# The sample rows' embedding gate and value in four column groups of 256 columns

## The chip, the cores and the metric

## What is computed

One layer of a streaming encoder for 512 prompt rows and 32 sample rows of 1024 features, all in 32-bit floats. After attention comes an expert step (PEER): each row picks 16 experts in each of 8 heads, each expert a row of 1024 numbers `u` and one of 1024 numbers `v` in a table of 16384. Last comes the per-layer input embedding, to which the change belongs:

```
x = x + mla_and_band_attention(rmsnorm(x))
x = x + sum over picks of g * gelu(rmsnorm(x) . u[idx]) * v[idx]
x = x + sigmoid(rmsnorm(x) @ w_ple_gate) * (p @ w_ple_proj)
y = rmsnorm(x)
```

`w_ple_gate` is 1024 x 1024, `w_ple_proj` 256 x 1024.

## The kernel before

Each core owns 64 prompt rows and 4 sample rows (`OS` = 4). Its tile `x_own` has 68 partitions: the sample rows lie on partitions 64 to 67, the slice `sr`. PSUM is one tile `banks` (`ps`) of 8 banks of 512 columns.

The first 220 us are projections and attention. Then the expert stage begins. Its work is cut into 5 units: units 0, 1, 2 and 4 hold 16 picks of 128 row-and-head pairs each, unit 3 holds the sample rows in 4 picks; 68 picks (items 0 to 67) in all. One item is: GpSimd issues an indirect DMA that gathers 128 rows of 8 KB (`u` and `v` side by side) into one of six buffers `expert_rows` (L427); VectorE multiplies the `u` half with the normed rows and sums (L1645, the dot product); ScalarE applies Gelu (L1235); VectorE makes a small diagonal matrix `diag` from it (L1592, the weighing, done after the dot product of the next item); TensorE multiplies it with the `v` half and adds into PSUM bank 0 (L955, or L952 for the sample unit). A buffer is free again once TensorE has used it: GpSimd waits for the semaphore `expert_used` at item i - 5, that is for the use of item i - 6.

The order of work is written out by hand in `schedule()`. Beside items it places routing parts and, in the last unit (items 52 to 67), nine steps of the sample rows, whose expert sums are done by then. Step j runs on each engine after that engine's part of its item; steps 0 to 8 stand at items 53, 54, 56, 57, 59, 61, 63, 64 and 65. Step 0 adds the expert sums to `x_own` (VectorE). Step 1 turns the rows (L807) and multiplies the value (TensorE, through `accumulate`, L133), and takes squares and root (ScalarE). Step 2 scales the turned rows into `hpT_sample` and inverts the root (VectorE). Steps 3 and 4 multiply the two 512-column halves of the gate, 8 blocks of 128 features each (TensorE, L133). Step 5 applies the sigmoid (ScalarE, L1177). Step 6 multiplies gate and value (L1614) and adds to `x_own` (L1618, VectorE). Step 7 takes squares (L1169) and root (L1171, ScalarE), step 8 scales the result into `y_sample` (L1624, VectorE). Gelu, the root and the sigmoid lie in different tables, so ScalarE loads a table (ACT_TABLE_LOAD) at each turn between them.

After item 67 comes the tail for the prompt rows: VectorE adds bank 0 to the rows (L1657), TensorE turns them (L437) and multiplies the gate (L979), then sigmoid, sums, root, scaling (L1678) and the store of the result. In the trace a 32-bit matmul is recorded as two records, so x16 stands for 8 matmuls.

The output projection of the sample rows (L801) and its sum (L1494), and the sigmoid of the attention gates of the sample rows (L1122), already work in four groups of 256 columns with 4 rows on each of four partition ranges.

Of the kernel before, what the change touches and what calls it, by code (L numbers as in the profile page):

```python
# [24 lines left out]
P = 128  # L25
# [104 lines left out]
def accumulate(nc, out, pairs):  # L130
    n = len(pairs)
    for j, (lhs, rhs) in enumerate(pairs):
        last = nc.tensor.matmul(out, lhs, rhs, start=j == 0, stop=j == n - 1)  # L133
    return last

def layer(nc, d):
    with ExitStack() as outer:
        named = {}

        def S(name):
            if name not in named:
                named[name] = outer.enter_context(nc.semaphore(name))
            return named[name]
# [176 lines left out]
        with nc.Block("layer") as block:  # L321
# [109 lines left out]
            def _(pe):  # L431
# [468 lines left out]
                def sample_step(j):  # L900
                    if j == 1:

                        pe.wait_ge(S("sample_summed"), 2)
                        pe.wait_ge(S("score_in"), SAMPLE_UNIT + 1)
                        for c in range(KD):
                            last = sample_turned(ps[:, 7, OS * c:OS * (c + 1)], x[sr, c * P:(c + 1) * P])
                        last.then_inc(S("sample_turned"), 1)
                        pe.wait_ge(S("ple_value_in"), 1)
                        pe.wait_ge(S("qT_in"), PAIRS)
                        for n in range(2):  # L910
                            last = accumulate(nc, ps[sr, 1 + 2 * n, :], [(pT[:, c, sr], ple_proj[:, c, HALF * n:HALF * (n + 1)])
                                                                         for c in range(2)])
                        last.then_inc(S("sample_value_out"), 1)
                    if j in (3, 4):

                        n = j - 3
                        if n == 0:
                            await_panel("ple0")
                        pe.wait_ge(S("sample_hpT_in"), 1)
                        accumulate(nc, ps[sr, 4 + n, :], [(hpTs[:, c, :], ple_gate[n][:, c, :]) for c in range(KD)]  # L920
                                   ).then_inc(S("sample_gate_out"), 1)

                i = 0
                for step in steps:
# [65 lines left out]
            def _(act):  # L990
# [173 lines left out]
                def sample_step(j):  # L1164

                    if j in (1, 7):
                        sums, roots = (43, 44) if j == 1 else (46, 47)
                        act.wait_ge(S("sample_summed"), 2 if j == 1 else 4)
                        done(nc.scalar.activation(y_sample[sr, :], x[sr, :], ACT.Square, accum_out=small[sr, sums:sums + 1]))  # L1169
                        after()  # L1170
                        nc.scalar.activation(small[sr, roots:roots + 1], small[sr, sums:sums + 1], ACT.Sqrt,  # L1171
                                             bias=const[sr, C_EPS:C_EPS + 1], scale=1.0 / D).then_inc(S("sample_rooted"), 1)
                    if j == 5:
                        act.wait_ge(S("sample_inverted"), 1)
                        for n in range(2):
                            act.wait_ge(S("sample_gate_out"), n + 1)
                            nc.scalar.activation(gate_sample[sr, HALF * n:HALF * (n + 1)], ps[sr, 4 + n, :], ACT.Sigmoid,  # L1177
                                                 scale=small[sr, 45:46]).then_inc(S("sample_gate_in"), 1)

                i = 0  # L1180
                for step in steps:
# [81 lines left out]
            def _(dve):  # L1263
# [4 lines left out]
                def done(ins):  # L1268

                    count[0] += 1  # L1270
                    ins.then_inc(S("vector_step"), 1)
# [323 lines left out]
                def sample_step(j):  # L1595
# [6 lines left out]
                    if j == 2:  # L1602
                        dve.wait_ge(S("sample_turned"), 1)
                        tensor_tensor(hpTs[:, :, :], ps[:, 7, 0:KD * OS].rearrange("p (c t) -> p c t", c=KD),
                                      gain[:, G_PLE:G_PLE + KD].unsqueeze(2).to_broadcast([P, KD, OS]), ALU.mult
                                      ).then_inc(S("sample_hpT_in"), 1)
                        dve.wait_ge(S("sample_rooted"), 1)
                        nc.vector.reciprocal(small[sr, 45:46], small[sr, 44:45]).then_inc(S("sample_inverted"), 1)
                    if j == 6:
                        dve.wait_ge(S("sample_value_out"), 1)  # L1610
                        for n in range(2):
                            cols = slice(HALF * n, HALF * (n + 1))
                            dve.wait_ge(S("sample_gate_in"), n + 1)
                            done(tensor_tensor(gate_sample[sr, cols], gate_sample[sr, cols], ps[sr, 1 + 2 * n, :], ALU.mult))  # L1614
                        after()
                        for n in range(2):
                            cols = slice(HALF * n, HALF * (n + 1))
                            tensor_tensor(x[sr, cols], x[sr, cols], gate_sample[sr, cols], ALU.add).then_inc(S("sample_summed"), 1)  # L1618
# [199 lines left out]
```

## Time and profile before

| | us |
|---|---|
| median of 3 runs | 466.91 |
| lowest, highest | 465.12, 474.89 |
| profiled execution | 465.18 |
| its span on the slowest core (core 4) | 463.4 |
| fastest core (core 3) | 452.9 |
| TensorE busy on core 4 | 378.1 |
| VectorE busy | 220.8 |
| ScalarE busy | 125.0 |
| GpSimd busy | 92.3 |
| HBM traffic over the span | 272 GB/s |

All of it but the runs comes from one profiled execution, and the rows below are of its slowest core unless they say otherwise. Times of rows count from the start of the span. The span is a little shorter than the execution's own time, as something lies before the first and behind the last instruction. Busy shares over the whole span mix stages with different limits.

### The profile page before, as it was taken

The numbers are of one execution on the slowest core, as the hardware profiler recorded it, in microseconds if no ns is written. First come the engines' busy times: TensorE is split into PE (matmuls) and PEld (weight loads), VectorE is DVE, ScalarE is ACT, GpSimd is POOL, SyncE is SP. The second block draws the span as 40 slices with busy tenths as digits, with TensorE's granted clock in tenths as the row PEclk, the third lists the DMA queues.
The fourth block names the chain that finished last, engine by engine and source line by source line (L and its number), as shares of the span: only waits on it lengthen the run. The fifth ranks groups of instructions, "written<-read, shape, count | busy, mean of one in ns | idle before, by whom it ended". The sixth has DMA issues, their size and how long they took to land.

```text
span 463.4 us, 5451 instructions; the slowest of 8 cores (452.9 to 463.4 us)
## 1 busy us (share of the span) xinstructions
PE 378.1 (82%) x2092; PEld 177.0 (38%) x2092; DVE 220.8 (48%) x576; ACT 125.0 (27%) x278; POOL 92.3 (20%) x85
## 2 busy tenths in 40 slices
PE   2989999999999999998786777856666667699583
PEld 2979966863354344344342233301110011111132
DVE  1952342010901362247277676677667444644642
ACT  3754051130632232115213112130012000402524
POOL 1600000000000000000523343334444344332100
PEclk9989899999888998989889875875555557789888
DMA  7999414049999687999899999999999999999601
GB/s 196 333 331 320 155 62 122 1 151 326 337 263 299 181 283 273 284 358 339 292 324 337 335 344 340 340 339 327 338 330 344 347 342 347 343 301 334 243 1 23
DMA packets 16929, 126.09 MB, mean 272 GB/s; under 512 B 2652, under 2 KB 3428, under 8 KB 5112
## 3 DMA queue, kind: packets, MB, share of 16 engines
q0 software_dynamic: 9792, 71.31, 45.2%
q1 hardware_dynamic: 7112, 54.44, 36.6%
q8 instruction: 16, 0.26, 0.2%
q14 instruction: 9, 0.07, 0.0%
HBM read 125.11 MB, written 0.88 MB: 272 GB/s over the span
## 4 chain that ended last, share of the span: by engine, by line
PE 49%; DMA 33%; issue 6%; DVE 5%; SPq 4%; ACT 2%; POOL 0%; DVEq 0%; ACTq 0%
DMA expert_rows<-in_uv,idx 25%; PE banks L133 15%; PE banks L955 6%; DMA sel<-in_sel 5%; PE banks L613 4%; SPq L325 3%; DMA expert_rows<-in_uv,idxS 3%; PE banks L437 2%; PE banks L468 2%; PE banks L620 2%; PE banks L583 2%; PE banks L527 2%; PE banks L533 2%; PE banks L529 2%; PE banks L772 2%
## 5 line engine op out<-in xcount | busy, mean ns | idle before, releaser
L955 PE MATMUL banks<-expert_rows,diag 128*64 128x512 f32 x256 | 99.5, 877 | 58.6 <-DVE diag L1592 58.5
L1645 DVE SCALAR_TENSOR_TENSOR expert_rows<-expert_rows,hf_rep 128x1024 f32<-128x1024 f32 x64 | 78.4, 1224 | 69.3 <-DMA expert_rows<-in_uv,idx 69.2
L427 POOL DMA_INDIRECT expert_rows<-in_uv,idx x64 | 76.8, 1200 | 136.8 <-PE banks L955 111.7
L955 PEld LDWEIGHTS banks<-expert_rows,diag 128*64 128x64 f32 x256 | 16.9, 174 | 127.8 <-DVE diag L1592 119.9
L1235 ACT ACTIVATE act<-pre 128x1 f32<-128x1 f32 x68 | 13.6, 202 | 148.6 <-DVE expert_rows L1645 148.4
L418 POOL MEMSET qTS<- 128x576 f32 x1 | 0.6, 578 | 184.5 <-DVE x_own L1494 184.5
L1592 DVE TENSOR_SCALAR diag<-const,act,g 128x64 f32<-128x64 f32 x64 | 19.9, 311 | 3.7 <-ACT act L1235 3.6
L833 PE MATMUL banks<-ring,hfT 128*64 128x256 f32 x128 | 18.3, 423 | 1.2 <-issue 1.0
L613 PE MATMUL banks<-ring,h_tail 128*64 128x512 f32 x64 | 17.2, 660 | 0.0
L444 PE MATMUL banks<-latent_high,h_high 128*128 128x288 f32 x40 | 7.9, 336 | 8.6 <-ACT latent_high L1024 8.6
L833 PEld LDWEIGHTS banks<-ring,hfT 128*64 128x64 f32 x128 | 9.8, 149 | 8.7 <-issue 4.8
L133 PE MATMUL banks<-ring,h_tail 128*68 128x384 f32 (+1 forms) x32 | 13.0, 563 | 0.0
L854 PE MATMUL banks<-ring,hfT_sample 128*32 128x128 f32 x256 | 11.8, 327 | 0.9 <-issue 0.9
L952 PE MATMUL banks<-expert_rows,diag 128*4 128x512 f32 x16 | 9.8, 756 | 2.9 <-DVE diag L1592 2.9
L468 PE MATMUL banks<-h_high,w_low 128*128 128x272 f32 x64 | 10.4, 303 | 1.9 <-DVE w_low L1307 1.9
L854 PEld LDWEIGHTS banks<-ring,hfT_sample 128*32 128x32 f32 x256 | 9.2, 132 | 5.7 <-issue 5.6
L1313 DVE TENSOR_TENSOR bandK<-banks,rstd 128x272 f32<-128x272 f32 x8 | 3.4, 439 | 16.3 <-PE banks L468 13.8
L413 POOL TENSOR_SCALAR h_tail<-h,gain 128x96 f32<-128x96 f32 x8 | 8.8, 1112 | 11.4 <-DMA ring<-in_latent 8.3
L468 PE MATMUL banks<-h_high,w_high 128*128 128x272 f32 x64 | 10.1, 304 | 0.5 <-DVE bandK L1313 0.5
L1235 ACT ACT_TABLE_LOAD x8 | 10.3, 1283 | 0.1
L1371 DVE COPY qlP<-banks 128x256 f32<-128x256 f32 x2 | 0.8, 425 | 19.7 <-PE banks L561 19.7
L444 PEld LDWEIGHTS banks<-latent_high,h_high 128*128 128x128 f32 x40 | 6.9, 230 | 8.6 <-ACT latent_high L1024 8.6
(310 smaller groups left out, 604.9 us busy)
## 6 DMA issues: line engine op xcount, KB each, us to landing
ring<-in_gate SPq DMA_DIRECT2D x4, 2048.0 KB, 18.7
ring<-in_query SPq DMA_DIRECT2D x4, 2048.0 KB, 20.2
ring<-in_out SPq DMA_DIRECT2D x2, 2048.0 KB, 10.7
ring<-in_bk SPq DMA_DIRECT2D x1, 2048.0 KB, 17.4
ring<-in_up SPq DMA_DIRECT2D x1, 2048.0 KB
ring<-in_bv SPq DMA_DIRECT2D x1, 2048.0 KB, 22.4
ring<-in_bq SPq DMA_DIRECT2D x1, 2048.0 KB, 27.3
ring<-in_mla_cache SPq DMA_DIRECT2D x1, 2048.0 KB, 10.0
```

Of the source, the lines that this page charges most:

```text
L133: last = nc.tensor.matmul(out, lhs, rhs, start=j == 0, stop=j == n - 1)
L325: sp.dma_start(tile, d[name]).then_inc(S(sem), 16)
L427: nc.gpsimd.indirect_dma_start(buf[:, i % BUFS, :], None, d["uv"], bass.IndirectOffsetOnAxis(which, 0)).then_inc(S(f"expert_in{i % BUFS}") ...
L444: mm = nc.tensor.matmul(ps[:, 2 + t, 0:LATW], rows[:, c, tokens], weights[:, c, 0:LATW], start=first, stop=last)
L468: mm = nc.tensor.matmul(out, weights[:, c, f], rows[:, c, t], start=first and c == 0, stop=last and c == KD - 1)
L613: last = nc.tensor.matmul(ps[64 * n:64 * n + 64, bank, :], h_tail[:, c, 0:CH], w[n][:, c, :], start=c == 0, stop=c == KD - 1)
L833: last = nc.tensor.matmul(ps[64 * hh:64 * hh + 64, 2, 0:2 * P], hfT[:, c, :], w[:, c, 2 * P * hh:2 * P * (hh + 1)], start=c == 0, stop=c = ...
L854: last = nc.tensor.matmul(ps[32 * a:32 * a + 32, 1, 0:P], hfTs[:, c, :], w[:, c, a * P:(a + 1) * P], start=c == 0, stop=c == KD - 1)
L955: last = nc.tensor.matmul(ps[64 * n:64 * n + 64, 0, :], diag[:, i % 4, :], vector, start=i == 0, stop=i == len(items) - 1)
L1235: nc.scalar.activation(act_[:, i % 4:i % 4 + 1], pre[:, i % 4:i % 4 + 1], ACT.Gelu).then_inc(S("activated"), 1)
L1592: tensor_scalar(diag[:, i % 4, 0:pairs.shape[1]], pairs, act_[:, i % 4:i % 4 + 1], weight, ALU.mult, ALU.mult).then_inc(S("diag_ready"), 1)
L1645: nc.vector.scalar_tensor_tensor(row, row, 1.0, (repS if step[1] == SAMPLE_UNIT else rep)[:, :], ALU.mult, ALU.mult, accum_out=pre[:, i % ...
```

## The change

The weights of the value and gate products of the sample rows have 4 columns (the 4 sample rows), so their results fill 4 partitions. Before, each matmul moved 512 columns and all results landed on partitions 64 to 67: the value in banks 1 and 3, the gate in banks 4 and 5. Now each block of 128 features is multiplied in four matmuls of 256 columns, one for each group of 32 columns of the array, and the results land on partitions 0 to 3, 32 to 35, 64 to 67 and 96 to 99 of one bank: the value in the first half of bank 1, the gate in that of bank 4. Steps 3 and 4 now each take 4 of the 8 feature blocks for all 1024 columns, where before each took all blocks for 512 columns; so the gate is complete only after step 4, and one signal tells of it. The sigmoid (ScalarE) and the product of gate and value (VectorE) each become four instructions of 256 columns, each reading another partition range and writing to partitions 64 to 67. The sigmoid's scale has to lie on the partitions it reads, so the reciprocal of the root is taken four times.

```diff
--- before.py
+++ after.py
@@ -907,18 +907,23 @@
                         last.then_inc(S("sample_turned"), 1)
                         pe.wait_ge(S("ple_value_in"), 1)
                         pe.wait_ge(S("qT_in"), PAIRS)
-                        for n in range(2):
-                            last = accumulate(nc, ps[sr, 1 + 2 * n, :], [(pT[:, c, sr], ple_proj[:, c, HALF * n:HALF * (n + 1)])
-                                                                         for c in range(2)])
+                        for c in range(2):
+                            for a in range(4):
+                                last = nc.tensor.matmul(ps[32 * a:32 * a + OS, 1, 0:2 * P], pT[:, c, sr],
+                                                        ple_proj[:, c, 2 * P * a:2 * P * (a + 1)], start=c == 0, stop=c == 1)
                         last.then_inc(S("sample_value_out"), 1)
                     if j in (3, 4):
 
-                        n = j - 3
-                        if n == 0:
+                        if j == 3:
                             await_panel("ple0")
                         pe.wait_ge(S("sample_hpT_in"), 1)
-                        accumulate(nc, ps[sr, 4 + n, :], [(hpTs[:, c, :], ple_gate[n][:, c, :]) for c in range(KD)]
-                                   ).then_inc(S("sample_gate_out"), 1)
+                        for c in range(4 * (j - 3), 4 * (j - 2)):
+                            for a in range(4):
+                                last = nc.tensor.matmul(ps[32 * a:32 * a + OS, 4, 0:2 * P], hpTs[:, c, :],
+                                                        ple_gate[a // 2][:, c, 2 * P * (a % 2):2 * P * (a % 2 + 1)],
+                                                        start=c == 0, stop=c == KD - 1)
+                        if j == 4:
+                            last.then_inc(S("sample_gate_out"), 1)
 
                 i = 0
                 for step in steps:
@@ -1171,11 +1176,12 @@
                         nc.scalar.activation(small[sr, roots:roots + 1], small[sr, sums:sums + 1], ACT.Sqrt,
                                              bias=const[sr, C_EPS:C_EPS + 1], scale=1.0 / D).then_inc(S("sample_rooted"), 1)
                     if j == 5:
-                        act.wait_ge(S("sample_inverted"), 1)
-                        for n in range(2):
-                            act.wait_ge(S("sample_gate_out"), n + 1)
-                            nc.scalar.activation(gate_sample[sr, HALF * n:HALF * (n + 1)], ps[sr, 4 + n, :], ACT.Sigmoid,
-                                                 scale=small[sr, 45:46]).then_inc(S("sample_gate_in"), 1)
+                        act.wait_ge(S("sample_inverted"), 4)
+                        act.wait_ge(S("sample_gate_out"), 1)
+                        for a in range(4):
+                            r = slice(32 * a, 32 * a + OS)
+                            nc.scalar.activation(gate_sample[sr, 2 * P * a:2 * P * (a + 1)], ps[r, 4, 0:2 * P], ACT.Sigmoid,
+                                                 scale=small[r, 45:46]).then_inc(S("sample_gate_in"), 1)
 
                 i = 0
                 for step in steps:
@@ -1605,13 +1611,14 @@
                                       gain[:, G_PLE:G_PLE + KD].unsqueeze(2).to_broadcast([P, KD, OS]), ALU.mult
                                       ).then_inc(S("sample_hpT_in"), 1)
                         dve.wait_ge(S("sample_rooted"), 1)
-                        nc.vector.reciprocal(small[sr, 45:46], small[sr, 44:45]).then_inc(S("sample_inverted"), 1)
+                        for a in range(4):
+                            nc.vector.reciprocal(small[32 * a:32 * a + OS, 45:46], small[sr, 44:45]).then_inc(S("sample_inverted"), 1)
                     if j == 6:
                         dve.wait_ge(S("sample_value_out"), 1)
-                        for n in range(2):
-                            cols = slice(HALF * n, HALF * (n + 1))
-                            dve.wait_ge(S("sample_gate_in"), n + 1)
-                            done(tensor_tensor(gate_sample[sr, cols], gate_sample[sr, cols], ps[sr, 1 + 2 * n, :], ALU.mult))
+                        for a in range(4):
+                            cols = slice(2 * P * a, 2 * P * (a + 1))
+                            dve.wait_ge(S("sample_gate_in"), a + 1)
+                            done(tensor_tensor(gate_sample[sr, cols], gate_sample[sr, cols], ps[32 * a:32 * a + OS, 1, 0:2 * P], ALU.mult))
                         after()
                         for n in range(2):
                             cols = slice(HALF * n, HALF * (n + 1))
```

## Rows read from the trace of the kernel before

**Rows 1.** the spans and clocks of the cores, the slowest one
```profile
core 4: 463.4 us, clock 0.820
```

**Rows 2.** windows of core 4: busy us (instructions) by engine, granted clock, DMA share, GB/s
```profile
368.00:384.00 16.00, 10.22 (x21) 1.57 (x22) 7.37 (x16) 1.11 (x6) 7.31 (x6) 0.50 1.00 347
411.00:421.00 10.00, 10.00 (x32) 2.22 (x30) 4.68 (x10) 0.61 (x3) 3.09 (x3) 1.00 0.98 323
421.00:430.00 9.00, 9.00 (x28) 1.81 (x26) 3.02 (x8) 2.96 (x5) 2.78 (x2) 1.00 0.96 342
430.00:436.00 6.00, 2.18 (x12) 0.41 (x10) 4.50 (x9) 1.77 (x5) 1.88 (x2) 1.00 0.47 146
436.00:447.00 11.00, 7.94 (x20) 1.31 (x20) 6.10 (x14) 4.49 (x8) 0.00 (x0) 0.69 0.31 128
430.00:432.00 2.00, 1.23 (x8) 0.32 (x6) 0.56 (x2) 1.45 (x3) 1.26 (x2) 1.00 0.21 86
```

**Rows 3.** the chain of waits, core 4: start us, us, engine and line
```profile
405.16 5.47 PE banks L133 x8
...
413.35 6.96 PE banks L133 x16
...
422.18 6.97 PE banks L133 x16
...
447.97 2.74 PE banks L979 x24
...
451.25 4.49 PE banks L979 x40
```

**Rows 4.** TensorE's timeline: picks at full and half clock, core 4; last row core 0
```profile
380.45 1.97 PE L955 MATMUL banks<-expert_rows,diag 128*64 128x512 f32 x4 [1.40 <-DVE diag L1592]
...
396.04 1.08 PE L955 MATMUL banks<-expert_rows,diag 128*64 128x512 f32 x4 [0.93 <-DVE diag L1592]
...
429.07 1.94 PE L955 MATMUL banks<-expert_rows,diag 128*64 128x512 f32 x8
...
443.05 3.61 PE L955 MATMUL banks<-expert_rows,diag 128*64 128x512 f32 x8 [0.29 <-DVE diag L1592]
...
437.71 5.39 PE L955 MATMUL banks<-expert_rows,diag 128*64 128x512 f32 x12 [2.43 <-DVE diag L1592]
```

**Rows 5.** GpSimd's timeline, the last two gathers of core 4
```profile
430.43 0.94 POOL L427 DMA_INDIRECT expert_rows<-in_uv,idx  x1 [5.75 <-PE banks L955]
431.68 0.94 POOL L427 DMA_INDIRECT expert_rows<-in_uv,idx  x1 [0.30 <-issue]
```

**Rows 6.** VectorE's timeline in the last unit, core 4
```profile
391.74 1.23 DVE L1645 SCALAR_TENSOR_TENSOR expert_rows<-expert_rows,hf_rep 128x1024 f32<-128x1024 f32 x1 [1.60 <-DMA expert_rows<-in_uv,idx]
...
422.65 1.22 DVE L1645 SCALAR_TENSOR_TENSOR expert_rows<-expert_rows,hf_rep 128x1024 f32<-128x1024 f32 x1 [1.33 <-DMA expert_rows<-in_uv,idx]
...
431.75 1.29 DVE L1614 TENSOR_TENSOR hf_repS<-hf_repS,banks 4x512 f32<-4x512 f32 x2
433.07 1.28 DVE L1618 TENSOR_TENSOR x_own<-x_own,hf_repS 4x512 f32<-4x512 f32 x2
...
438.85 1.28 DVE L1624 SCALAR_TENSOR_TENSOR hf<-x_own,small,g_fin 4x1024 f32<-4x1024 f32 x1
...
441.54 1.22 DVE L1645 SCALAR_TENSOR_TENSOR expert_rows<-expert_rows,hf_rep 128x1024 f32<-128x1024 f32 x1
...
446.70 0.88 DVE L1657 TENSOR_TENSOR g_ffn<-g_ffn,banks 128x128 f32<-128x128 f32 x4 [3.35 <-PE banks L955]
```

**Rows 7.** TensorE's timeline at the output projection of the sample rows, core 4
```profile
198.83 2.28 PE L801 MATMUL banks<-ring,mergedT 128*4 128x256 f32 x32
201.05 0.49 PE L437 MATMUL banks<-const,x_own 64*128 64x64 f32 x4
```

**Rows 8.** lines L1122 and L1494: ns min/median/max, first and last start
```profile
L1122 ACT ACTIVATE gate<-banks,rcol x8: 462/464/467, 133.9 to 139.5; 4x256 f32<-4x256 f32 x8
...
L1494 DVE TENSOR_TENSOR x_own<-x_own,banks x4: 413/418/425, 204.4 to 205.6; 4x256 f32<-4x256 f32 x4
```

## The prediction

> **What bounds the kernel now.** I began with the table of the cores: the time is that of the slowest core, and that is core 4 with a span of 463.4 us [rows 1]. All rows are of that core unless one says otherwise. The profiled execution took 465.18 us, so 1.78 us lie around the span; the median of the runs, 466.91 us, lies 1.73 us above the profiled execution.
>
> The windows by stage come next. From 368 to 384 us the core's DMA engines are busy all the time and bring 347 GB/s, while TensorE works 10.2 of 16 us, at a granted clock of 0.50, its lower level of 1.2 GHz [rows 2]. This is the expert stage: 68 gathers of 128 rows of 8 KB, 1.05 MB each, set its pace. The edited steps lie in its last unit, items 52 to 67. There TensorE is busy all of 411 to 430 us, yet the DMA engines still show shares of 0.98 and 0.96 [rows 2]: six buffers of gathered rows cover most of TensorE's backlog. So the 14 us of gate products are mostly not lost. The question is what they delay at the very end.
>
> The chain of waits tells that. From 404 us on it no longer runs through the gathers but through TensorE: the value products (5.47 us), one half of the gate (6.96), the other half (6.97) [rows 3]. TensorE's own timeline shows how picks heap up behind: two picks run back to back at 429.07, where one pick, 1.08 us at full clock or 1.97 at half, should come every 3 us [rows 4]. The queue of gathers shows the damage: the last two gathers are issued at 430.43 and 431.68, after 5.75 us without an issue, because a buffer comes free only when TensorE has used it [rows 5]. And the DMA share falls to 0.21 from 430 to 432 [rows 2]: the queue ran dry.
>
> Last, VectorE. It waits for the second sigmoid, starts the sample rows' sums only at 431.75, and then has four dot products, two sums and the final scaling to do. The dot product of item 67 starts at 441.54, and the tail, which is fixed work, runs from 446.70 [rows 6].
>
> **The change, part by part.** Value: four products of 512 columns in 5.47 us become eight of 256 columns in four column groups. The price is in the trace: L801 has this very shape (4 columns of weights, 256 moving columns, four groups), 16 matmuls (32 records) in 2.28 us at full clock [rows 7], 0.143 us for one. So the value costs 1.1 us at full clock, 2.3 at half. Gate: 16 products in 13.9 us become 32, 4.6 us at full clock and 9.1 at half. Together 19.4 us become between 5.7 and 11.4. That column groups are worth a factor of 3 here (13.9 over 4.6) and not 4 fits the Trainium skill's page TensorE: Matmul & The Clock Gate, section Part 3: Packing small matmuls, which says that weight loads overlap running matmuls only in other row groups. By the full factor of four the gate would cost 3.5 us; the trace sides with the dearer figure.
>
> Backlog: at half clock a pick takes 1.97 us and one half of the gate 4.6, together 6.5 against a pace of 3.0. The two halves, two picks apart, leave TensorE at most 3.5 - 1.0 + 3.5 = 6 us behind, and 1.0 us less with each further pick; at full clock 0.4 us. Now one half alone, with a pick, sets it back by 5 us. Six buffers in flight are 18 us of transfers, so no gather should now come late. The switch between the two kinds of groups I cost at nothing: in [rows 7] a turn of a 64-row tile starts at 201.05, before the preceding group's modelled end at 201.11. If that cover is deceptive, four switches of some tenths of a microsecond only enlarge a backlog that the buffers take.
>
> ScalarE: two sigmoids become four of 0.46 us [rows 8], 1.85 us, some half a microsecond more than two of 512 columns, between the same two table loads; the wait for the second gate half goes. Queued behind it is only the activation of the next item, for which VectorE asks one dot product later. VectorE: two products of the sums step become four of 0.42 us [rows 8], 1.67 us instead of 1.29; three more reciprocals near 405 us lie in its idle time, well under half a microsecond. The waits on the sigmoids are now already met. No DMA is added, and neither SP's nor POOL's queue gets another instruction.
>
> Where the last gather lands. By count: item 52 is dotted at 391.74 and item 62 at 422.65 [rows 6]. The gathers of items up to 65 had landed when the queue ran dry near 430.3: (430.3 - 391.74) / 13 = 2.97 us each. Two more put item 67 at 436.2. By bytes: after 430 us still 146 GB/s x 6 us + 128 x 11 = 2.28 MB [rows 2], of which 2.1 MB are these two gathers; at 342 GB/s, the rate of 421 to 430 us, 6.1 us, so 436.4. Some 0.6 us of the dips in the share may come back on top. Pace by the first ten alone (3.09 us) gives 438.1. So 435.6 to 438.1; I take 436.3, where two of the three counts meet.
>
> VectorE must be able to follow. Its sums step (1.67 + 1.28 us) starts once item 63 is dotted and item 62 weighed, near 425.8, and ends near 428.8. ScalarE's root and two table loads then take what they take now, from the end of the sums at 434.35 to the final scaling at 438.85, 4.5 us [rows 6]; so the scaling starts at 433.3 and ends at 434.6. The dot of item 66 follows to 435.8, its predecessor's weighing to 436.1. The dot of item 67 then starts at 436.1 at the earliest. That is close to 436.3: transfers and VectorE meet, so a faster queue would bring little more.
>
> From the start of the last dot to the tail it is 446.70 - 441.54 = 5.16 us now [rows 6], with the last two picks at half clock (3.61 us, [rows 4]). After the change three picks come close together; on core 0 three such picks take 5.39 us [rows 4], and from the weighing of item 65 at 436.1 that makes 441.5, which is again 436.3 + 5.2. The sum: the last dot at 436.3 instead of 441.54, 5.2 us less, the rest unchanged. Span 458.2, the profiled execution 460.0, and with the same distance to the median 461.7 us, 1.1% less. Bounds: 3.4 us (landing at 438.1) and 5.9 us (landing at 435.6); half a microsecond on either side for the clock in the last picks.
>
> **Rivals.** First, slower than before: TensorE loses its full clock in the tail. Now it is continuously busy for 19 us and holds 1.00 from 411 to 430 us [rows 2]; after the change it works a third of the time after 420 us and will show 0.50, as from 368 to 384. The tail's gate products take 2.74 and 4.49 us at full clock [rows 3]; at half clock throughout they cost 7.2 us more. 7.2 - 5.2 = 2.0 us slower, median 468.9. It decides as soon as 5.2 of these 7.2 us run at half clock. For it speaks that the clock stayed at 0.50 under just such a load of single picks. Against it: now too the last two picks run at half clock from 443.05, and the tail right behind them is at full clock again; the last picks will again be back to back. The Trainium skill's page TensorE: Matmul & The Clock Gate, section HAM oscillation, describes this rival: work in short groups with DMA waits between them starts each group at the lower clock. In this trace the picks from 368 to 384 us agree with it, and the tail doesn't.
>
> Second, the memory, not the core's queue, sets the landings: the dry stretch on this core let other cores' rows through, and a queue kept full everywhere only slows each. For it: this core got 323 GB/s from 411 to 421 us with its engines busy, and 342 later [rows 2]. At 323 GB/s, the 16.8 MB of the last unit's gathers take 3 us longer than at 342, and the gain is 2.2 us: median 464.7. With a rate that falls further it ends at no change, 466.9.
>
> Third, the gain is larger: the dips themselves come from gathers issued in bunches after a pause, and vanish with steady issues. 342 instead of 323 GB/s for 10 us is 0.6 us, the bunches ahead of 411 us some more, and picks at full clock give back 1.8 us (two at 1.08 and not 1.97). That makes 5.2 + 3 = 8.2, median 458.7. VectorE's own chain speaks against much of it.
>
> Fourth, the four groups don't run beside each other: value and gate then cost 19.4 us as now, plus half a microsecond for the sigmoids. Median 467.4. The rows of L801 leave this little room.
>
> **How the numbers follow.** Forecast 0.70 (460.9 to 463.5), slower by the clock 0.06, memory 0.13, larger gain 0.09, no overlap 0.02. The predicted time is the forecast's, 461.7. For 8 in 10 the range takes in the larger gain's centre and the near half of the memory case: 458.6 to 465.5. Faster by over 2% means below 457.6: 0.05, the far end of the larger gain. Slower by over 2% means above 476.2, for which even the clock rival is too small: 0.03. Within 2% remains 0.92; 2% is about what a measurement of this kernel can tell from no change.
>
> **What the profile after would show.** The gate as 32 matmuls (64 records) in 4.6 us or, in part, double that; no pause of 5.75 us ahead of the last gathers, and no share of 0.21 before the DMA ends; the DMA ending near 436; no wait of VectorE for the sigmoids; the last dot near 436.3; 0.50 as the granted clock in the last picks and 1.00 in the tail's gate products; a tail of the same length from the first sum with bank 0 on. The prediction is wrong if the last dot comes when the gathers land later than 438, or if the tail grows.

## The result, and the profile after

The changed kernel takes 462.98 us (median of 10 runs, 461.45 to 465.64) against 466.67 us (10 runs, 464.97 to 474.89) before. The ratio is 0.989 with a 95% interval of 0.985 to 0.993: faster by 1.1%, which by the bound of 2% counts as the same. Forecast were 461.7 us, a ratio of 0.989. The medians of all executions lie closer together (3.7 us, a ratio of 0.992). In many executions some cores ran at a lower clock: ratios compare executions that are alike in this and stand only where there were enough of them, the table below names the cores used where a profile had both sorts, and in the profile of the gate thrice all cores ran so, which may make its marks about 1 us late (1.1 and 1.3 us where one profile had both sorts).

The profiled execution took 461.17 us with a span of 459.3 us, now on core 5: 4.0 and 4.1 us less than before ([rows 1] answers to this).

```profile
core 5: 459.3 us, clock 0.811
```

The same windows as in [rows 2]: busy us of each engine with instructions, granted clock, DMA share, GB/s.

```profile
368.00:384.00 16.00, 10.37 (x22) 1.40 (x19) 7.28 (x15) 1.01 (x5) 6.84 (x5) 0.50 0.99 341
411.00:421.00 10.00, 8.48 (x76) 2.31 (x76) 4.31 (x9) 0.52 (x3) 4.34 (x3) 0.83 1.00 316
421.00:430.00 9.00, 4.13 (x12) 0.69 (x12) 5.66 (x13) 4.92 (x9) 1.87 (x2) 0.73 1.00 335
430.00:432.00 2.00, 0.15 (x2) 0.15 (x4) 1.97 (x5) 0.38 (x2) 0.00 (x0) 0.50 1.00 360
430.00:436.00 6.00, 3.68 (x8) 0.72 (x8) 4.58 (x9) 4.32 (x7) 0.00 (x0) 0.55 0.95 354
436.00:447.00 11.00, 8.61 (x44) 3.64 (x44) 4.89 (x16) 2.88 (x9) 0.00 (x0) 0.84 0.03 9
```

The share of 0.21 in 430 to 432 us is now 1.00: the queue no longer runs dry, and the last 2 MB are nearly through by 436 us (the last packet ends at 437.06), where before the transfers went on at 128 GB/s beyond it. TensorE is busy 4.1 of 9 us from 421 on, where it had no pause. But the rate from 411 to 421 us is 316 GB/s, no higher than the 323 before. The trace also holds the moment at which the semaphore of each gather reached its count; I call it the landing, and a dot that waits for its gather starts 0.02 us behind it. From the landing of item 52 to that of item 65 it is 40.3 us before and 40.6 after, on the mean of the cores. So steady issues gained nothing there: the dips were not due to the pauses between issues.

TensorE's timeline on core 5 (start, us, line, tiles), answering [rows 3, 4]: the value, a pick, the first and the last records of both gate halves, picks.

```profile
403.88 1.89 PE L912 MATMUL banks<-ple_proj,pT 128*4 128x256 f32 x16
...
411.03 1.50 PE L960 MATMUL banks<-expert_rows,diag 128*64 128x512 f32 x4 [2.18 <-DVE diag L1598]
412.46 0.59 PE L922 MATMUL banks<-ring,hpT_sample 128*4 128x256 f32 x2
...
415.20 0.38 PE L922 MATMUL banks<-ple,hpT_sample 128*4 128x256 f32 x2
...
417.93 1.08 PE L960 MATMUL banks<-expert_rows,diag 128*64 128x512 f32 x4 [1.34 <-DVE diag L1598]
418.94 0.39 PE L922 MATMUL banks<-ring,hpT_sample 128*4 128x256 f32 x2
...
420.47 0.39 PE L922 MATMUL banks<-ple,hpT_sample 128*4 128x256 f32 x2
421.13 1.08 PE L960 MATMUL banks<-expert_rows,diag 128*64 128x512 f32 x4 [0.28 <-DVE diag L1598]
...
438.98 3.55 PE L960 MATMUL banks<-expert_rows,diag 128*64 128x512 f32 x8 [0.29 <-DVE diag L1598]
```

The value takes 1.89 us where it took 5.47. The first gate half runs from 412.46 to 415.57, partly at half clock; the second from 418.94 to 420.85, 0.28 us ahead of the pick at 421.13, so 16 matmuls in 1.9 us. Between the picks TensorE again waits for VectorE. GpSimd's queue, answering [rows 5]: the last two gathers are issued after pauses of 2.3 and 2.0 us, not 5.75.

```profile
422.50 0.94 POOL L427 DMA_INDIRECT expert_rows<-in_uv,idx  x1 [2.26 <-PE banks L960]
425.44 0.94 POOL L427 DMA_INDIRECT expert_rows<-in_uv,idx  x1 [2.01 <-PE banks L960]
```

VectorE's timeline, answering [rows 6]: the dots of items 52, 63 and 67, the sums, the second root's reciprocal, the scaling, the tail.

```profile
390.90 1.22 DVE L1652 SCALAR_TENSOR_TENSOR expert_rows<-expert_rows,hf_rep 128x1024 f32<-128x1024 f32 x1 [1.43 <-DMA expert_rows<-in_uv,idx]
...
425.72 1.22 DVE L1652 SCALAR_TENSOR_TENSOR expert_rows<-expert_rows,hf_rep 128x1024 f32<-128x1024 f32 x1 [1.70 <-DMA expert_rows<-in_uv,idx]
...
427.21 1.77 DVE L1621 TENSOR_TENSOR hf_repS<-hf_repS,banks 4x256 f32<-4x256 f32 x4
429.01 1.28 DVE L1625 TENSOR_TENSOR x_own<-x_own,hf_repS 4x512 f32<-4x512 f32 x2
...
434.60 0.15 DVE L1628 RECIPROCAL small<-small 4x1 f32<-4x1 f32 x1 [1.35 <-ACT small L1176]
434.79 1.28 DVE L1631 SCALAR_TENSOR_TENSOR hf<-x_own,small,g_fin 4x1024 f32<-4x1024 f32 x1
...
437.48 1.22 DVE L1652 SCALAR_TENSOR_TENSOR expert_rows<-expert_rows,hf_rep 128x1024 f32<-128x1024 f32 x1
...
442.58 0.88 DVE L1664 TENSOR_TENSOR g_ffn<-g_ffn,banks 128x128 f32<-128x128 f32 x4 [3.30 <-PE banks L960]
```

It no longer waits for a sigmoid: L1621 starts right behind the dot of item 63 and the weighing of item 62. The one wait left is the 1.35 us for ScalarE's root, and the dot of item 67 again starts behind other work of VectorE. The chain of waits (start us, us, what) runs through a gather up to 425.7 us, no longer through the products, and the tail is as long as before:

```profile
412.81 12.89 DMA expert_rows<-in_uv,idx
...
438.98 3.58 PE banks L960 x8
...
443.85 2.74 PE banks L984 x24
...
447.13 4.49 PE banks L984 x40
```

The last two picks still run at half clock (3.58 us; on core 3 alone they ran at full clock, 1.94), and the tail's gate products still at full clock, with the same 2.74 and 4.49 us as in [rows 3].

### The profile page after: what moved, and what is told of

It reads as the page before. It is cut to its first block, busy times and chain, and to the rows that moved or that the text cites. A ratio compares the mean times of both kernels' runs of the same rounds, so it can differ in the third digit from the quotient of the medians.

```text
span 459.3 us, 5538 instructions; the slowest of 8 cores (450.1 to 459.3 us)
## 1 busy us (share of the span) xinstructions
PE 366.3 (80%) x2132; PEld 176.3 (38%) x2132; DVE 221.6 (48%) x581; ACT 125.5 (27%) x280; POOL 92.2 (20%) x85
## 4 chain that ended last, share of the span: by engine, by line
PE 41%; DMA 40%; issue 6%; DVE 5%; SPq 4%; ACT 2%; POOL 1%; DVEq 0%; ACTq 0%
DMA expert_rows<-in_uv,idx 30%; PE banks L133 9%; PE banks L960 6%; DMA sel<-in_sel 5%; PE banks L613 3%; SPq L325 3%; DMA expert_rows<-in_uv,idxS 3%; DMA ring<-in_a_proj 2%; PE banks L468 2%; PE banks L437 2%; PE banks L620 2%; PE banks L527 2%; PE banks L583 2%; PE banks L533 2%; PE banks L772 2%
## 5 line engine op out<-in xcount | busy, mean ns | idle before, releaser
L960 PE MATMUL banks<-expert_rows,diag 128*64 128x512 f32 x256 | 102.0, 893 | 66.2 <-DVE diag L1598 66.2
L1241 ACT ACTIVATE act<-pre 128x1 f32<-128x1 f32 x68 | 13.8, 202 | 149.9 <-DVE expert_rows L1652 149.8
L833 PEld LDWEIGHTS banks<-ring,hfT 128*64 128x64 f32 x128 | 11.9, 160 | 6.8 <-issue 2.4
L1319 DVE TENSOR_TENSOR bandK<-banks,rstd 128x272 f32<-128x272 f32 x8 | 3.4, 439 | 16.3 <-PE banks L468 13.8
L1241 ACT ACT_TABLE_LOAD x8 | 10.3, 1283 | 0.1
L468 PEld LDWEIGHTS banks<-h_high,w_low 128*128 128x128 f32 x64 | 9.2, 204 | 2.3 <-DVE w_low L1313 2.3
```

Of the source, the lines that this page charges most:

```text
L468: mm = nc.tensor.matmul(out, weights[:, c, f], rows[:, c, t], start=first and c == 0, stop=last and c == KD - 1)
L833: last = nc.tensor.matmul(ps[64 * hh:64 * hh + 64, 2, 0:2 * P], hfT[:, c, :], w[:, c, 2 * P * hh:2 * P * (hh + 1)], start=c == 0, stop=c = ...
L960: last = nc.tensor.matmul(ps[64 * n:64 * n + 64, 0, :], diag[:, i % 4, :], vector, start=i == 0, stop=i == len(items) - 1)
L1241: nc.scalar.activation(act_[:, i % 4:i % 4 + 1], pre[:, i % 4:i % 4 + 1], ACT.Gelu).then_inc(S("activated"), 1)
```

## A finer measure

The time of the whole kernel varies by half a percent, and the stages ahead of the edit vary as well. So I also read in each profile, on every core, the start of the dot of item 52 and what follows it, up to the start of the tail (VectorE's first sum with bank 0). On core 5 above that is 442.58 - 390.90 = 51.68 us; [rows 6] give 446.70 - 391.74 = 54.96 for core 4 before. Means over the cores, in us from the dot of item 52 (the last but one column from the last dot):

| kernel | last gather issued | last dot | last dot to tail | tail starts |
|---|---|---|---|---|
| before | 40.1 | 50.0 | 5.3 | 55.3 |
| after | 34.4 | 46.5 | 4.7 | 51.15 |
| after, again | 34.3 | 46.3 | 4.9 | 51.1 |
| value alone (cores 4 to 7) | 39.3 | 49.6 | 5.4 | 55.0 |
| gate alone (cores 2 to 7) | 34.8 | 46.35 | 4.9 | 51.2 |
| gate twice | 33.9 | 46.5 | 4.9 | 51.3 |
| gate thrice | 36.8 | 49.5 | 4.7 | 54.2 |
| before, steps 5 to 8 left out | 40.4 | 48.6 | 5.2 | 53.8 |
| after, steps 5 to 8 left out (cores 0, 1, 6, 7) | 33.9 | 45.65 | 4.9 | 50.6 |
| steps 6 to 8 earlier | 34.3 | 46.3 | 4.4 | 50.65 |
| filler, items 60 to 65 | 35.0 | 46.9 | 4.9 | 51.8 |
| earlier, filler 60 to 65 | 34.6 | 46.4 | 4.3 | 50.7 |
| earlier, filler 58 to 64 | 35.4 | 46.2 | 3.6 | 49.9 |
| the same, again | 35.1 | 46.0 | 3.6 | 49.7 |

From the tail's start to the start of its last VectorE instruction it is 12.6 us on every core of before and after. Single cores of one profile differ by up to 2 us in where the tail starts (before: 54.7 to 56.5); the two profiles of the changed kernel agree to 0.1 us on the mean.

## The experiments

**The value alone.** The kernel before, with only this, and VectorE's product in four parts:

```diff
-for n in range(2):
-    last = accumulate(nc, ps[sr, 1 + 2 * n, :], [(pT[:, c, sr], ple_proj[:, c, HALF * n:HALF * (n + 1)]) for c in range(2)])
+for c in range(2):
+    for a in range(4):
+        last = nc.tensor.matmul(ps[32 * a:32 * a + OS, 1, 0:2 * P], pT[:, c, sr], ple_proj[:, c, 2 * P * a:2 * P * (a + 1)], ...)
```

> The kernel before with the value alone in four column groups (gate as before in two halves of 512 columns). Theory A (the gain is TensorE's backlog between the value and the end of the second gate half): the value shrinks from 5.5 to 1.9 us, but the first gate half cannot start before item 57 is weighed, near 411.7 us, so it starts only about 0.9 us earlier than at 413.3. The second sigmoid and the last dot come 0.9 us earlier: about 465.8 us against 466.7, ratio 0.998. Rival (the gain goes with the TensorE time saved, 3.6 of 13): a quarter to a third of 5.2 us, 1.4 us or more. Rival (the clock's or VectorE's instruction forms decide): nothing.

Measured: ratio 1.002 (0.997 to 1.007), the tail at 55.0 us. TensorE's timeline of core 5:

```profile
396.50 1.89 PE L912 MATMUL banks<-ple_proj,pT 128*4 128x256 f32 x16
...
403.73 1.08 PE L956 MATMUL banks<-expert_rows,diag 128*64 128x512 f32 x4 [1.65 <-DVE diag L1593]
404.74 7.03 PE L133 MATMUL banks<-ring,hpT_sample 128*4 128x512 f32 x16
...
413.56 7.03 PE L133 MATMUL banks<-ple,hpT_sample 128*4 128x512 f32 x16
```

The value is as short as in the changed kernel, but the pick of item 57 at 403.73 first waits 1.65 us for its diagonal matrix, and the gate starts behind it. The time saved in the value became idle time. The last dot comes 0.3 us earlier on the mean of cores 4 to 7 (49.95 to 49.6), less than the 0.9 expected, and the tail not at all (55.1 before on the same cores).

**The gate alone.** The changed kernel with the value put back as in the first lines of the diff above.

> The changed kernel with the value again in two accumulations of 512 columns on partitions 64 to 67. Theory A: nearly the whole gain stays, since each gate half takes 2.3 to 3.2 us and not 7: ratio to before about 0.990, 462 us; no pause near 6 us ahead of the last two gathers. Rival (saved TensorE time counts evenly): two thirds of the gain, 0.993.

Measured: 466.23 us in the one comparable execution, against a median of 469.98 us beside it, too few for a ratio; and the tail at 51.2 us, as in the changed kernel. By the marks in the stage the gate alone is the whole gain.

**The gate thrice.** Only TensorE's time goes back to where it was:

```diff
-for c in range(4 * (j - 3), 4 * (j - 2)):
-    for a in range(4): ... ps[32 * a:32 * a + OS, 4, 0:2 * P] ...
+for again in range(3):
+    for c in range(4 * (j - 3), 4 * (j - 2)):
+        real = again == 2
+        for a in range(4): ... ps[32 * a:32 * a + OS, 4 if real else 5, 0:2 * P] ...
```

> The changed kernel with each gate half multiplied three times in four column groups, twice into a bank nobody reads. TensorE time of the gate is then about 13.8 us at full clock, as before the change, while everything on ScalarE and VectorE is as after it. Theory A: the time goes back to that of before, 466.7 us within 1 us (ratio 0.998 to 1.003), the last two gathers are again issued late and the DMA queue runs dry. Rival (the gain comes from elsewhere: the sums on four partition ranges, one wait for the gate instead of two): it stays at 463 us, ratio 0.991.

Measured: ratio 1.001 (0.998 to 1.004). GpSimd's and ScalarE's timelines on core 4:

```profile
430.98 1.26 POOL L427 DMA_INDIRECT expert_rows<-in_uv,idx  x1 [4.74 <-PE banks L963]
432.54 0.93 POOL L427 DMA_INDIRECT expert_rows<-in_uv,idx  x1 [0.30 <-issue]
```

```profile
429.80 1.28 ACT L1186 ACT_TABLE_LOAD   x1 [4.13 <-PE banks L924]
431.09 1.93 ACT L1186 ACTIVATE hf_repS<-banks,small 4x256 f32<-4x256 f32 x4
```

The pause of 4.74 us ahead of the last two gathers is back, and so is a wait of ScalarE for the gate, 4.13 us. The gain is TensorE's time: what the edit does to ScalarE and VectorE is all still in this kernel, and in the stage three of the four microseconds won are lost again. One part of the expectation missed: the queue did not run dry (the last gather is issued at 36.8 us, not 40.1, and the tail starts at 54.2, not 55.3). The three gates take 10.6 us and not the 13.8 I had reckoned (below), so the backlog is smaller than in the kernel before. The last dot is late all the same (49.5 us), by the sigmoids: the last gather lands only 0.6 us later than in the changed kernel (46.8 us behind item 52's, not 46.2), but its dot starts 2.8 us behind the landing, not 0.4. So this run shows what a late gate costs by way of the sigmoids; what it costs by way of the gathers is shown further down, where the sample rows' end is left out. The sigmoids now need both halves, and a table load of 1.28 us and 1.93 us of sigmoids follow, where in the kernel before the table load and the first sigmoid lay beside the second half.

**The gate twice.** The same with `range(2)`, halfway.

> The changed kernel with each gate half multiplied twice in four column groups, once into a bank nobody reads: 9.2 us of TensorE at full clock, midway between one (4.6, the tail 51.1 us after the dot of item 52) and three (13.8, 54.2). Theory A with a threshold (the backlog costs nothing until the gate ends later than ScalarE wants it, near item 61): 51.1 to 51.6. Rival (each us of TensorE costs its share): 52.7.

Measured: the tail at 51.3 us. ScalarE on core 5 waits 1.31 us for the gate and no more, and nothing behind it is late:

```profile
414.44 1.28 ACT L1186 ACT_TABLE_LOAD   x1 [1.31 <-PE banks L924]
415.73 1.93 ACT L1186 ACTIVATE hf_repS<-banks,small 4x256 f32<-4x256 f32 x4
```

So the second gate, 3.5 us of products, costs 0.2 us, and the third, 3.5 more, costs 2.9, or about 1.9 if the marks of that run are 1 us late. It is a threshold, not a price per microsecond.

**The end of the sample rows left out.** ScalarE's steps 5 and 7 and VectorE's steps 6 and 8 are taken away (the sample rows' output is left out); once from the kernel before, once from the changed one. Step 8 keeps one reciprocal for the signal to the store:

```diff
-if j == 5: ... ACT.Sigmoid ...
-if j == 6: ... gate_sample * value, x + ...
-if j == 8: ... scalar_tensor_tensor(y_sample[sr, :], ...)
+if j == 8: nc.vector.reciprocal(small[sr, 22:23], small[sr, 45:46]).then_inc(S("sample_y_ready"), 1)
```

> The kernel before without the sample rows' steps 5 to 8: no sigmoid, no sums, no second root and no final scaling on ScalarE and VectorE (the sample rows' output is left out of the computation); TensorE's products stay. What is left is the late gathers alone. Measured from the dot of item 52 in the profile, mean of the cores: the tail begins at 55.3 us before and at 51.1 after the change. Theory D (two things cost about alike: gathers issued late because of TensorE's backlog, and VectorE's wait for the second sigmoid): the tail begins near 52.9, so 2.4 us off. If the gathers alone set it: 55.3 as before. If the wait for the sigmoid alone set it: 51 as after the change.

> The changed kernel without the sample rows' steps 5 to 8 (their output is left out of the computation). Theory E (after the change the landing of the last gather and VectorE's steps meet): the tail begins 50.6 to 51.1 us after the dot of item 52, against 51.1 with the steps. Rival (VectorE's steps are the limit): below 50, more than 1 us off.

Measured: from the kernel before 53.8 us, from the changed one 50.6, which is 0.5 less than with the steps and at the lower end of what was expected; four cores (49.2 to 51.6) can't tell it from 51.15. VectorE of the first, core 4, the dots of items 66 and 67:

```profile
431.30 1.23 DVE L1625 SCALAR_TENSOR_TENSOR expert_rows<-expert_rows,hf_rep 128x1024 f32<-128x1024 f32 x1 [3.20 <-DMA expert_rows<-in_uv,idx]
...
435.11 1.23 DVE L1625 SCALAR_TENSOR_TENSOR expert_rows<-expert_rows,hf_rep 128x1024 f32<-128x1024 f32 x1 [2.34 <-DMA expert_rows<-in_uv,idx]
```

Both now wait for a gather (3.20 and 2.34 us), as nothing else is left to wait for. So the late gathers alone cost 53.8 - 50.6 = 3.2 us (2.7 by the 51.15 with the steps), and the wait for the second sigmoid, on top of them, 55.26 - 53.83 = 1.4 us. I had expected 52.9: the two do not cost alike, the gathers are two thirds. And after the change the gathers set the end to within 0.5 us, whether VectorE has the steps to do or not.

**The changed kernel again, and steps 6 to 8 one item earlier.**

```diff
-for j, k in enumerate((1, 2, 4, 5, 7, 9, 11, 12, 13)):
+for j, k in enumerate((1, 2, 4, 5, 7, 9, 10, 11, 12)):
```

> The changed kernel once more, as the measure for the runs beside it on the same chip: ratio to before 0.989, 461 to 464 us.

> The changed kernel with the sample rows' steps 6, 7 and 8 one item earlier (items 62, 63, 64 instead of 63, 64, 65). Theory B (after the change VectorE and ScalarE set the last dot, by the sums at item 63, the root's table load and the scaling, 11.8 us from the dot of item 63 to that of item 67): the last dot waits for its gather only, 0.5 to 1.2 us earlier: ratio to before 0.987. Rival (the gather of item 67 lands no earlier than 437 us): no difference to the changed kernel.

Measured: 0.988 (0.983 to 0.993) for the first, 0.991 (0.987 to 0.995) for the second: no difference that the time can tell. The profile shows why. The last dot of core 5, with the steps earlier:

```profile
425.81 1.22 DVE L1652 SCALAR_TENSOR_TENSOR expert_rows<-expert_rows,hf_rep 128x1024 f32<-128x1024 f32 x1 [1.45 <-DMA expert_rows<-in_uv,idx]
```

It waits 1.45 us for its gather, and so does the last dot of every other core (1.0 to 2.4 us). VectorE was free earlier, and the last dot came at 46.3 us, as in the changed kernel. The expectation of 0.5 to 1.2 us there failed: in the changed kernel the last dot starts only 0.4 us behind the landing of its gather, so no more could be won. What moved is the spread of the last picks: 4.4 us from the last dot to the tail and not 4.7 to 4.9.

**Filler for the clock.** Three matmuls of 256 columns behind picks, read by nobody:

```diff
+if 60 <= i <= 65:
+    for _ in range(3):
+        nc.tensor.matmul(ps[:, 5, 0:2 * P], const[:, C_IDENT:C_IDENT + P], const[:, 0:2 * P], start=True, stop=True)
```

> The changed kernel with three matmuls of 256 columns that nobody reads after each pick of items 60 to 65, 1.3 us of TensorE at full clock each time. Theory C (the last picks are on the path and run at half clock, two in 3.55 us, for want of work before them): with the granted clock at 1.00 up to the end the last two picks take 1.9 us, 1.6 us off: ratio to before 0.986. Rival (the clock falls all the same, or falls later, in the tail): no gain, or 0.5 to 1 us lost.

Measured: 0.991 (0.987 to 0.996), the tail at 51.8 us, 0.7 later; the expected 1.6 us off did not come. TensorE on core 7:

```profile
424.67 2.93 PE L965 MATMUL banks<-const 128*128 128x256 f32 x6
...
431.30 1.56 PE L965 MATMUL banks<-const 128*128 128x256 f32 x6
432.79 1.94 PE L960 MATMUL banks<-expert_rows,diag 128*64 128x512 f32 x8
```

The last two picks take 1.94 us and not 3.55, so the clock is full there. But the filler behind item 65 stands in front of them until 432.79, and at 424.67 it ran at half clock itself (2.93 us against 1.56). That explains why nothing was won from the last dot to the tail (4.9 us). Of the 0.7 lost, 0.4 are a later last dot (46.9 us, 48.3 on one core), whose cause the run doesn't show.

> Both at once: steps 6 to 8 one item earlier and the filler matmuls. If both theories hold and add, 2.1 to 2.8 us below the changed kernel: ratio to before 0.983 to 0.985, about 460 us. If only the filler works, 0.986.

Measured: 0.987 (0.982 to 0.993), the tail at 50.7 us, no better than the steps earlier without filler (50.65). The two did not add up. So the filler was moved to items 58 to 64, with none in front of the last two picks.

> The changed kernel with steps 6 to 8 one item earlier and three filler matmuls that nobody reads behind each pick of items 58 to 64, none behind item 65. Theory C: what the filler of items 60 to 65 gained by the clock it lost by standing in the way of item 66. Without that, from the last dot to the tail 3.5 us on each core instead of 4.4 to 4.9: the tail begins 49.9 us after the dot of item 52 and not 51.1; ratio to before 0.985. Rival: the clock falls between items 64 and 66 all the same, and it stays at 50.7.

> The version with steps 6 to 8 one item earlier and filler matmuls behind items 58 to 64, once more for its ratio: 5.4 us less than before from the dot of item 52 to the tail (49.9 against 55.3), so 0.985 to 0.988 of the time before, up to 1.2 us under the changed kernel.

TensorE and VectorE on core 5 of the first of these two (filler behind item 64, the pick of item 65, the last two picks; the tail's sums):

```profile
423.33 1.56 PE L965 MATMUL banks<-const 128*128 128x256 f32 x6
424.82 1.08 PE L960 MATMUL banks<-expert_rows,diag 128*64 128x512 f32 x4
426.50 1.94 PE L960 MATMUL banks<-expert_rows,diag 128*64 128x512 f32 x8 [0.60 <-DVE diag L1601]
```

```profile
428.48 0.88 DVE L1667 TENSOR_TENSOR g_ffn<-g_ffn,banks 128x128 f32<-128x128 f32 x4 [1.68 <-PE banks L960]
```

From the last dot to the tail it is 3.6 us on the mean of both runs, and the tail starts at 49.9 and 49.7 us, 1.3 to 1.4 us ahead of the changed kernel's. The ratio of the second is 0.988 (0.983 to 0.994). Against the steps earlier without filler (50.65 us) that is 0.8 to 1.0 us. The stage is faster, as expected; that the kernel is, the times can't tell, as the interval is four times as wide as the gain. The first of the two has no ratio.

## Why the prediction was right, and where its terms were off

The mechanism held; the main term of the sum rested on a wrong reading. The gate's products delayed the last gathers and the second sigmoid, and shrinking them freed both; the gate thrice brings the time back (1.001), and the gate alone gives all of the gain. The traces let the 4.1 us by which the tail starts earlier be split, on the mean of the cores: the last gather lands 1.9 us earlier (48.1 to 46.2, from the landing of item 52), its dot follows the landing by 0.4 us and not 2.0, and from that dot to the tail it is 0.6 less. Of the second rival, the memory, 0.3 us can be seen: items 53 to 65 land in 40.6 us and not 40.3, where that rival needed 3. The fourth, no overlap, is excluded by 1.9 us for half a gate. The first, the clock in the tail, did not happen: the picks after 421 us fell back to half clock as forecast (0.73 from 421 to 430 us, 0.55 from 430 to 436), yet the tail's 2.74 and 4.49 us are unchanged. Why the tail gets the full clock back is not shown; it did so before the change too. The third, the larger gain, fell with the dips that stayed.

*The gate* was forecast at 4.6 us at full clock and 9.1 at half. The first half, partly at half clock, took 3.1 us and the second 1.9, so 5.0 in all; at full clock it would be 3.8, and the steady rate is better still. In the run with the gate thrice, core 4, 48 matmuls (96 records) lie between the picks of 416.15 and 422.45. The first line is of the records that read the weights in `ring`, half of all 192; the last is a window: busy us of TensorE, of its weight loads and of the other engines, granted clock, DMA share, GB/s.

```profile
L924 PE MATMUL banks<-ring,hpT_sample x96: 378/379/380, 417.2 to 429.3; 128*4 128x256 f32 x96
```

```profile
416.15 1.08 PE L963 MATMUL banks<-expert_rows,diag 128*64 128x512 f32 x4 [1.21 <-DVE diag L1601]
...
422.45 1.94 PE L963 MATMUL banks<-expert_rows,diag 128*64 128x512 f32 x8
```

```profile
418.00:420.00 2.00, 2.00 (x44) 1.00 (x40) 1.31 (x3) 0.20 (x1) 0.45 (x1) 1.00 1.00 344
```

From 417.16 to 422.45 that is 5.29 us for 48, 0.110 us each, 3.5 us for 32. That is the full factor of four over the 13.9 us, which the prediction had set aside on the strength of L801 (0.143 us each), read together with the Trainium skill's page TensorE: Matmul & The Clock Gate, section Part 3: Packing small matmuls. That page says that weight loads overlap running matmuls only in other row groups. This trace doesn't agree: all matmuls here use all 128 rows, the loads of 4 columns take 1.00 of the 2 us from 418 to 420, and they cost nothing visible. Why L801 is slower per matmul (437 ns for a record against 379) was not tried and stays open. For the time it made no difference, as the run with the gate twice shows.

*Where the last gather lands* was the term that was mis-sized. I had the last dot 44.6 us after that of item 52 (436.3 - 391.74) and measured 46.7 on core 4, 46.6 on core 5, 46.5 on the mean. That is just past the prediction's own outer bound for the landing (438.1, or 46.4 us after the dot of item 52). The fault is one reading. The prediction took 430.3 us, where the DMA traffic thins out, for the landing of item 65. The windows of core 4 before show a trickle behind it:

```profile
430.00:430.50 0.50, 0.50 (x6) 0.12 (x2) 0.00 (x0) 0.50 (x1) 0.07 (x1) 1.00 0.59 246
430.50:431.00 0.50, 0.50 (x4) 0.00 (x0) 0.00 (x0) 0.50 (x1) 0.50 (x1) 1.00 0.20 82
431.00:431.50 0.50, 0.01 (x2) 0.00 (x0) 0.09 (x1) 0.45 (x3) 0.37 (x1) 1.00 0.04 16
```

The last packet ends at 431.62 and item 65 lands at 431.93, 1.6 us later than read. From the landing of item 52 (391.64) that is 3.10 us per item, not 2.97: the pace of the first ten, 3.09 us, held all along, and the count by it, which the prediction kept as its outer bound, was right (15 x 3.09 = 46.4). The count by bytes started from the same 430.3, so that it met the first proved nothing; with both moved by 1.6 us they give 437.8 and 438.0. The term of 5.2 us brought 3.1 on core 4 (49.8 to 46.7) and 3.5 on the mean.

*VectorE's chain*: from the start of the sums to the last dot 436.1 - 425.8 = 10.3 us were forecast, and 437.48 - 427.21 = 10.3 measured; only its start was late. By the prediction's own rows the dot of item 63 starts near 425.7 (422.65 and one item more) and the sums behind it near 427.2; the 425.8 left out that dot and its weighing, 1.4 us. With 427.2 the last dot would have come no earlier than 437.5. That VectorE and the landing would meet did hold: 0.4 us lie between landing and dot, and with the steps earlier every core waits for the gather.

*From the last dot to the tail* I had the 5.2 us unchanged; the mean fell from 5.3 to 4.7 us, which gave 0.6 us back; the prediction didn't have that, so it is luck that two misses partly cancel. The backlog and six buffers covering it held, and the switch of groups showed no cost. The value was worth nothing, where the prediction had counted it with the gate in one backlog; that was harmless, as the sum went by the last gather and not by time saved.

In all, 5.2 us were forecast for the slowest core and 4.1 came; the ratio of the runs, 0.989, agrees with both within its interval of 3.1 to 7.1 us. That it equals the forecast to the third digit is luck.

## What to carry to other kernels

A large saving on a busy engine is worth only what it takes off the last thing that someone waits for: here 12.5 us less of products gave 4, a second gate of 3.5 us cost 0.2, and a third 1.9 to 2.9. Look for the two or three waits that the backlog ends in, near the end of the stage, and price those. For the landing of the last of a row of transfers take the pace from landing to landing in the steady stretch, dips included, and not the moment at which the traffic thins out; two counts that start from one reading don't confirm each other. And judge an edit of one stage by marks in the trace inside that stage, on every core, where the whole time varies by more than the gain.

## What the runs showed of the hardware

Four column groups with 4-column weights ran at the full factor of four at full clock, 0.110 us for a 32-bit matmul of 128 rows by 256 columns, against 0.143 us for the same shape at L801. The last gather's semaphore reached its count 0.3 us behind its last packet (before and after, on the mean of the cores), and a dot that waited for its gather started 0.02 us behind that. With single picks every 3 us the granted clock was 0.50 (368 to 384 us). With three filler matmuls (1.56 us) behind each pick of items 58 to 64 it was 1.00 on core 5 right to the end of the stage, and the last two picks took 1.94 us instead of 3.6:

```profile
404.00:429.00 25.00, 21.11 (x110) 9.65 (x108) 16.57 (x36) 10.05 (x19) 4.02 (x4) 1.00 0.74 258
```
